# Inverting the delta rule's triangular blocks level by level: a transpose in place of the third product, even columns alone, and the last two levels on parts of the TensorE array

## The chip, the cores and the metric

The kernel runs on one core of a Trainium2 chip. The metric is the device time of one execution in microseconds (us); lower is better. It is compared with the time of the kernel before, measured on the same chip.

## The reference

One inference step of a hybrid decoder layer for a prompt of 512 tokens and 8 sample tokens, model width 1024. A mixer (short gated convolution, Conformer convolution, gated DeltaNet with 4 heads of 128) is followed by a hierarchical mixture of 32 experts. The change lies in the gated delta rule of the prompt. Cut to that part:

```python
G = jnp.cumsum(gb, axis=-1)
diff = G[..., :, None] - G[..., None, :]
kk = jnp.einsum('nbhid,nbhjd->nbhij', kb, kb)
a_mat = bb[..., :, None] * kk * jnp.exp(jnp.where(strict, diff, -jnp.inf))
rhs = jnp.concatenate([vb * bb[..., None], kb * (bb * jnp.exp(G))[..., None]], axis=-1)
sol = lax.linalg.triangular_solve(a_mat, rhs, left_side=True, lower=True, unit_diagonal=True)
u, w = sol[..., :DV], sol[..., DV:]
...
v_new = u_c - jnp.einsum('bhck,bhkv->bhcv', w_c, s)
o_c = jnp.einsum('bhck,bhkv->bhcv', qd_c, s) + jnp.einsum('bhij,bhjv->bhiv', qk_c, v_new)
s = s * gl_c[..., None, None] + jnp.einsum('bhck,bhcv->bhkv', kd_c, v_new)
```

The kernel uses chunks of 128 tokens, so each head has four unit lower triangular matrices of 128x128 to invert.

## The kernel before, in words

All engines are programmed by hand, each with its own stream of instructions, and meet only at semaphores. The stages follow each other: input projection in split fp32 (L1899), the convolutions and gates beside it, the delta rule (about 198 to 326 us), output projection (L2086), routing, 32 experts whose weights (3 MB each) are fetched into four slots (L570 to L573, multiplied at L2255), and the final sum and norm. Three of the weight slots lie where the delta rule keeps its tiles and the convolved q, k and v; their loads are issued on SP after the delta rule's results.

The delta rule runs in two halves, `hp` = 0 and 1, with two heads each, `z` = 0 and 1. A head has four banks of PSUM from B = 4z: `ps[:, B]` to `ps[:, B + 3]`, a bank holding four 128x128 blocks, one to a chunk. `XX[z][:, 0]` holds X, the inverse so far (lower triangular), and `XX[z][:, 1]` its transpose. `AT` is the transposed matrix. The inverse doubles its diagonal blocks level by level: at level n (1 to 6, `LEVELS` is 7) blocks of m = 2^n are joined in pairs. VectorE masks from `AT` the part that joins them, `BT` (L1559, two buffers, made one level ahead). TensorE forms the first product t = BT^T X in bank B + 2 (L2035), ScalarE copies it to `t1` (L888, 128x512), TensorE forms X t in bank B and its transpose, t^T X^T, in bank B + 1 (L2042, L2043; at level 6 only the latter), and VectorE subtracts both banks from X and its transpose in one instruction (L1581, 128x1024). `four_products` (L1992) issues four matmuls of 128x128 by 128 columns; each fp32 matmul shows as two passes with a weight load each.

The order on TensorE within a level: first product of z = 0, of z = 1, then the work of `beside_level`, then the products that close the level for z = 0 and z = 1. The first product of the next level waits for the subtraction (`X_ready`) of its head. Beside the levels stand, on all engines, pieces of other work: in the first half the layer norm of mixer B (L1492 and the reciprocals L1497 on VectorE, L847 and L851 on ScalarE, L1975 on TensorE), in the second the step of the sample tokens (L1988, six small products a level; L1980, L1981) and the norm's rest (L1508, L1511, L1516). On VectorE the order is: masks of the next level, work beside the level, the two subtractions; on ScalarE: the two copies of t, then its work beside the level.

Ahead of level 1, VectorE makes X transposed from the identity and level 0's mask (L1551), TensorE turns it (L2027), and ScalarE copies the turned blocks to X (L884). After level 6 TensorE multiplies X transposed by the scaled keys (L1994, `kbG`), and the recurrence over the four chunks follows (L2055 to L2070).

Of the kernel before, what the change touches and what calls it, by code (L numbers as in the profile page):

```python
# [18 lines left out]
ALU = mybir.AluOpType  # L19
ACT = mybir.ActivationFunctionType  # L20
# [5 lines left out]
P = 128  # L26
# [4 lines left out]
TT = SEQ // P  # L31
# [20 lines left out]
NOWHERE = 1 << 20  # L52
SPLIT = 3
LEVELS = 7


QKV = [8, 9, 10, 11, 0, 1, 4, 5, 2, 3, 6, 7]
# [63 lines left out]
def build(nc, A, R):  # L121

    with ExitStack() as ctx:
# [17 lines left out]
        def sem(name):  # L141
            return ctx.enter_context(nc.semaphore(name))
# [7 lines left out]
        ps = ctx.enter_context(nc.psum_tensor("ps", [P, 8, 512], F32))  # L150
# [8 lines left out]
        x = keep("x", [P, NT, D])  # L159
# [95 lines left out]
        t1 = [delta(f"t1{z}", four) for z in range(2)]  # L255
# [7 lines left out]
        AT = [delta(f"AT{z}", four) for z in range(2)]  # L263
        att = [delta(f"att{z}", four) for z in range(2)]
        BT = [[delta(f"BT{z}{s}", four) for s in range(2)] for z in range(2)]
        XX = [delta(f"XX{z}", [P, 2, TT, P]) for z in range(2)]
# [23 lines left out]
        one, two = (route(n, [P, NT, NE]) for n in ("one", "two"))  # L290
# [94 lines left out]
        def both(z, n, each=1):  # L385


            turns, rest = divmod(n - 1, each)
            return (2 * turns + z) * each + rest + 1

        def pair(name):
# [2 lines left out]
        spread, eG_ready, D_ready, DT_ready = sem("spread"), sem("eG_ready"), sem("D_ready"), sem("DT_ready")  # L394
        kb_ready, scored, rows_done, A_ready, rows_scaled = (
            sem("kb_ready"), sem("scored"), sem("rows_done"), sem("A_ready"), sem("rows_scaled"))
        XT0_ready, X0_done, X0_ready, BT_ready, T1_done, T1_ready, T2_done, X_ready = (
            sem("XT0_ready"), sem("X0_done"), sem("X0_ready"), sem("BT_ready"), sem("T1_done"), sem("T1_ready"),
            sem("T2_done"), sem("X_ready"))
        wT_done, wT_ready, vn_done, vn_ready, S_done, S_ready, o_done, o_ready = (  # L400
            sem("wT_done"), sem("wT_ready"), sem("vn_done"), sem("vn_ready"), sem("S_done"), sem("S_ready"),
            sem("o_done"), sem("o_ready"))
# [271 lines left out]
        def _(act):  # L674
# [192 lines left out]
            for hp in range(2):  # L867
# [12 lines left out]
                        copy(DT[z][:, i, :], DT[z][:, i, :], ACT.Exp, bias=nG[:, i, h:h + 1]).then_inc(DT_ready, 1)  # L880
                    copy(kds[:, 0:TT, h], gdif[:, 0:TT, h], ACT.Exp).then_inc(DT_ready, 1)
                for z, h, B in pairs:
                    act.wait_ge(X0_done, both(z, hp + 1))
                    copy(XX[z][:, 0].rearrange("p a b -> p (a b)"), ps[:, B + 2, :], ACT.Copy).then_inc(X0_ready, 1)  # L884
                for n in range(1, LEVELS):
                    for z, h, B in pairs:
                        act.wait_ge(T1_done, both(z, (LEVELS - 1) * hp + n))
                        copy(t1[z][:, :, :].rearrange("p a b -> p (a b)"), ps[:, B + 2, :], ACT.Copy).then_inc(T1_ready, 1)  # L888
                    beside_level(hp, n)
                for z, h, B in pairs:  # L890
                    act.wait_ge(wT_done, both(z, hp + 1))
# [367 lines left out]
        def _(vec):  # L1259
# [274 lines left out]
            for hp in range(2):  # L1534
# [34 lines left out]
                    tt(vb[z][:, :, :], bank(B + 1), bcast(sc3[:, 0:TT, h], P), ALU.mult).then_inc(rows_scaled, 1)  # L1569
                for n in range(1, LEVELS):  # L1570
                    for z, h, B in pairs:
                        if n < LEVELS - 1:
                            mask_level(z, n + 1)
                    beside_level(hp, n)
                    for z, h, B in pairs:
                        vec.wait_ge(T2_done, both(z, (LEVELS - 1) * hp + n))
                        if n < LEVELS - 1:
                            xx, new = XX[z][:, :, :, :].rearrange("p x a b -> p x (a b)"), ps[:, B:B + 2, :]
                        else:
                            xx, new = XX[z][:, 1].rearrange("p a b -> p (a b)"), ps[:, B + 1, :]  # L1580
                        tt(xx, xx, new, ALU.subtract).then_inc(X_ready, 1)  # L1581
                for i in range(TT):
                    if hp == 1 and i == 2:
                        step_samples()
# [252 lines left out]
        def _(pe):  # L1837
# [154 lines left out]
            def four_products(bank, left, right, **flags):  # L1992
                for i in range(TT):
                    last = mm(ps[:, bank, i * P:(i + 1) * P], left(i), right(i), start=True, stop=True)  # L1994
                return last

            for hp in range(2):
# [26 lines left out]
                for z, h, B in pairs:  # L2024
                    pe.wait_ge(XT0_ready, both(z, hp + 1))
                    for i in range(TT):
                        last = turn(ps[:, B + 2, i * P:(i + 1) * P], XX[z][:, 1, i, :], ident)  # L2027
                    last.then_inc(X0_done, 1)
                for n in range(1, LEVELS):
                    for z, h, B in pairs:  # L2030
                        before = (LEVELS - 1) * hp + n
                        pe.wait_ge(BT_ready, both(z, before))
                        pe.wait_ge(X0_ready, both(z, hp + 1))
                        if n > 1:
                            pe.wait_ge(X_ready, both(z, before - 1))  # L2035
                        four_products(B + 2, lambda i: BT[z][n % 2][:, i, :], lambda i: XX[z][:, 0, i, :]).then_inc(T1_done, 1)
                    beside_level(hp, n)
                    for z, h, B in pairs:
                        pe.wait_ge(T1_ready, both(z, before))
                        if n == 1:  # L2040
                            pe.wait_ge(rows_scaled, both(z, 3 * hp + 3, 3))
                        if n < LEVELS - 1:  # L2042
                            four_products(B, lambda i: XX[z][:, 1, i, :], lambda i: t1[z][:, i, :])  # L2043
                        four_products(B + 1, lambda i: t1[z][:, i, :], lambda i: XX[z][:, 1, i, :]).then_inc(T2_done, 1)
                for z, h, B in pairs:
                    pe.wait_ge(X_ready, both(z, (LEVELS - 1) * (hp + 1)))
                    four_products(B + 2, lambda i: kbG[z][:, i, :], lambda i: XX[z][:, 1, i, :]).then_inc(wT_done, 1)
# [363 lines left out]
```

## Time and profile before

| | us |
|---|---|
| profiled execution, span from the first to the last instruction | 720.5 |
| runs: median of 3 (lowest, highest) | 720.27 (718.51, 724.18) |
| TensorE busy in the span | 644.8 (89%) |
| VectorE / ScalarE / GpSimd busy | 355.3 / 200.9 / 129.0 |
| mean granted TensorE clock | 0.971 of 2.4 GHz |

No other time is given for the profiled execution; its span stands 0.2 us above the median of the runs. PE is TensorE's matmul, PEld its weight loads, DVE VectorE, ACT ScalarE, POOL GpSimd. A busy TensorE isn't one at its peak, since matmuls are pipelined: the time from one start to the next (the pitch) tells more than the length of one.

### The profile page before, as it was taken

The numbers are of one execution on the slowest core, as the hardware profiler recorded it, in microseconds if no ns is written. First come the engines' busy times: TensorE is split into PE (matmuls) and PEld (weight loads), VectorE is DVE, ScalarE is ACT, GpSimd is POOL, SyncE is SP. The second block draws the span as 40 slices with busy tenths as digits, with TensorE's granted clock in tenths as the row PEclk, the third lists the DMA queues.
The fourth block names the chain that finished last, engine by engine and source line by source line (L and its number), as shares of the span: only waits on it lengthen the run. The fifth ranks groups of instructions, "written<-read, shape, count | busy, mean of one in ns | idle before, by whom it ended". The sixth has DMA issues, their size and how long they took to land.

```text
span 720.5 us, 12831 instructions
## 1 busy us (share of the span) xinstructions
PE 644.8 (89%) x4674; PEld 463.6 (64%) x4675; DVE 355.3 (49%) x705; ACT 200.9 (28%) x419; POOL 129.0 (18%) x226
## 2 busy tenths in 40 slices
PE   5998999999979998999999999787887799789885
PEld 4998998889869888894455655343343455455431
DVE  4657686879987748645765551111111112111237
ACT  6464366531432351234021201111111111101114
POOL 0010010200530010040011235311122223223110
PEclk9999999999989999999999979999999999999996
DMA  9232333233090000005961168999999999989836
GB/s 280 64 90 60 87 88 88 60 89 71 6 365 10 1 1 1 2 1 190 346 210 58 65 253 310 411 411 413 416 415 414 407 409 412 415 347 395 323 108 268
DMA packets 74792, 150.60 MB, mean 209 GB/s; under 512 B 14964, under 2 KB 51144, under 8 KB 66543
## 3 DMA queue, kind: packets, MB, share of 16 engines
q1 hardware_dynamic: 69167, 141.28, 53.1%
q0 software_dynamic: 5568, 8.54, 3.3%
q8 instruction: 38, 0.62, 0.4%
q14 instruction: 19, 0.16, 0.1%
HBM read 140.90 MB, written 18.20 MB: 221 GB/s over the span
## 4 chain that ended last, share of the span: by engine, by line
PE 68%; DMA 18%; DVE 8%; issue 2%; ACT 2%; SPq 0%; POOLq 0%; DVEq 0%; POOL 0%; ACTq 0%
PE ps L1899 21%; DMA wd<-w_down 17%; PE ps L2255 14%; PE ps L1994 8%; PE ps L2086 7%; DVE XX L1581 2%; PE ps L2207 2%; PE ps L2277 1%; PE ps L2296 1%; PE ps L2176 1%; PE ps L1912 1%; PE ps L1848 1%; DMA yk<-expert_rows 1%; PE ps L1988 1%; PE ps L2064 1%
## 5 line engine op out<-in xcount | busy, mean ns | idle before, releaser
L2255 PE MATMUL ps<-gu,xT 128*64 128x256 f32 x992 | 123.0, 392 | 35.2 <-DMA wd<-w_down 32.2
L1899 PE MATMUL ps<-hhi,whi 128*128 128x256 f32 (+1 forms) x416 | 121.1, 291 | 3.4 <-DVE wlo L1281 1.8
L2255 PEld LDWEIGHTS ps<-gu,xT 128*64 128x64 f32 x992 | 68.8, 139 | 85.4 <-issue 36.8
L1899 PE MATMUL ps<-hlo,whi 128*128 128x256 f32 (+1 forms) x416 | 118.8, 286 | 0.0
L1899 PE MATMUL ps<-hhi,wlo 128*128 128x256 f32 (+1 forms) x416 | 118.8, 286 | 0.0
L1760 DVE SCALAR_TENSOR_TENSOR gact<-gth,ps 128x128 f32<-128x128 f32 x32 | 9.2, 288 | 156.5 <-ACT gth L1013 156.5
L1899 PEld LDWEIGHTS ps<-hhi,whi 128*128 128x128 f32 x416 | 79.7, 192 | 7.9 <-issue 4.6
L1899 PEld LDWEIGHTS ps<-hhi,wlo 128*128 128x128 f32 x416 | 80.1, 192 | 0.0
L1899 PEld LDWEIGHTS ps<-hlo,whi 128*128 128x128 f32 x416 | 79.8, 192 | 0.0
L2255 PE MATMUL ps<-wd,aT 128*64 128x512 f32 x248 | 59.4, 600 | 0.0
L2086 PE MATMUL ps<-wout,yT 128*128 128x512 f32 x128 | 59.1, 602 | 0.0
L1204 POOL DMA_INDIRECT expert_rows<-ysb,scur x32 | 32.4, 1012 | 148.0 <-DVE ysb L1795 147.1
L1017 ACT ACTIVATE aT<-ps 128x128 f32<-128x128 f32 x32 | 8.9, 277 | 132.3 <-PE ps L2337 132.3
L1795 DVE COPY ysb<-ps 128x512 f32<-128x512 f32 x32 | 22.1, 692 | 46.2 <-PE ps L2255 46.2
L1375 DVE SCALAR_TENSOR_TENSOR yT<-ub,parab,yT 128x512 f32<-128x512 f32 x60 | 42.0, 747 | 0.2
L1581 DVE TENSOR_TENSOR XX<-XX,ps 128x1024 f32<-128x1024 f32 (+1 forms) x24 | 27.0, 1130 | 24.6 <-PE ps L1994 24.6
L2086 PEld LDWEIGHTS ps<-wout,yT 128*128 128x128 f32 x128 | 22.9, 190 | 23.4 <-issue 22.7
L1399 DVE SCALAR_TENSOR_TENSOR acc<-raw,parq,acc 128x544 f32<-128x544 f32 x36 | 28.5, 793 | 8.4 <-ACT acc L807 7.4
L1281 DVE TENSOR_TENSOR wlo<-wraw,whi 128x1024 fp32r<-128x1024 f32 x26 | 31.6, 1220 | 1.7 <-ACT whi L696 1.5
L2255 PEld LDWEIGHTS ps<-wd,aT 128*64 128x64 f32 x248 | 16.2, 136 | 22.7 <-issue 20.8
L1994 PE MATMUL ps<-XX,BT 128*128 128x128 f32 x192 | 26.1, 281 | 5.0 <-DVE XX L1581 5.0
L888 ACT ACTIVATE t<-ps 128x512 f32<-128x512 f32 x24 | 14.3, 597 | 57.9 <-PE ps L1994 57.9
(405 smaller groups left out, 979.9 us busy)
## 6 DMA issues: line engine op xcount, KB each, us to landing
gu<-w_gate SPq DMA_DIRECT2D x31, 1024.0 KB, 11.3
gu<-w_up SPq DMA_DIRECT2D x31, 1024.0 KB, 14.4
wd<-w_down SPq DMA_DIRECT2D x31, 1024.0 KB, 17.2
wraw<-w_in SPq DMA_DIRECT2D x26, 512.0 KB, 3.8
wout<-w_out SPq DMA_DIRECT2D x1, 4096.0 KB
yk<-expert_rows SPq DMA_DIRECT2D x8, 512.0 KB, 6.9
x<-x_prompt SPq DMA_DIRECT2D x4, 512.0 KB, 7.1
s<-state_delta SPq DMA_DIRECT2D x4, 512.0 KB, 6.2
```

Source lines behind the costliest of these rows:

```text
L888: copy(t1[z][:, :, :].rearrange("p a b -> p (a b)"), ps[:, B + 2, :], ACT.Copy).then_inc(T1_ready, 1)
L1204: nc.gpsimd.indirect_dma_start(out=yd, out_offset=bass.IndirectOffsetOnAxis(ap=scur[u][:, 0:1], axis=0), in_=ysb[u][:, :], in_offset=None, ...
L1281: nc.vector.tensor_tensor(wlo[s][:, :, :], wraw[s][:, :, :], whi[s][:, :, :], ALU.subtract).then_inc(w_lo, 1)
L1375: ins = stt(out=y, in0=tap, scalar=parab[:, t, j:j + 1], in1=y, op0=ALU.mult, op1=ALU.add)
L1399: ins = stt(out=a[:, :], in0=r[:, j:j + CV], scalar=parq[:, QKV[m], j:j + 1], in1=a[:, :], op0=ALU.mult, op1=ALU.add)
L1581: tt(xx, xx, new, ALU.subtract).then_inc(X_ready, 1)
L1795: nc.vector.tensor_copy(ysb[u][:, :], ps[:, 4 + u % 2, :]).then_inc(y_ready, 1)
L1899: last = mm(ps[:, 2 * (n % 2) + half, 0:hi - lo], weights[:, c, :], h[:, c, lo:hi], start=c == 0 and j == 0, stop=c == KT - 1 and j == len ...
L1994: last = mm(ps[:, bank, i * P:(i + 1) * P], left(i), right(i), start=True, stop=True)
L2086: last = mm(ps[:, 2 * (i % 2) + half, :], yT[:, k, tokens(ORDER[i])], wout[:, k, half * 512:(half + 1) * 512], start=k == 0, stop=k == KT - 1)
L2207: mm(ps[:, 3, :], ones, cst[:, C_ID:C_ID + 512], start=True, stop=True)
L2255: last = mm(ps[g * CAP:(g + 1) * CAP, bank, 0:width], left(c), right(c, g), start=c == 0, stop=c == steps - 1)
```

## The change

The third product of a level goes. In its place TensorE turns X (four transposes a head) in levels 2 to 5, and ScalarE copies the odd blocks of the turned X into X transposed. In levels 1 to 4 (`WIDE` is 4) both products have only the columns of the even blocks, 64 of 128 a chunk, with weights of 128x128 as before; the copy of t and the subtraction have 128x256. In levels 5 and 6 the products take from `AT` and X only the blocks that take part, on 32x32 and 64x64 parts of the array, so these levels need no mask; level 5's subtraction is three instructions of 32 partitions by 128, level 6's one of 64 by 256.

```diff
+WIDE = 4
...
+        def blocks(ap, n, odd):
+            axes = "p a b -> p (a b)" if len(ap.shape) == 3 else "p b -> p b"
+            return ap.rearrange(axes).rearrange("p (b two m) -> p b two m", two=2, m=1 << n)[:, :, odd, :]
...
                 for z, h, B in pairs:
-                    act.wait_ge(X0_done, both(z, hp + 1))
-                    copy(XX[z][:, 0].rearrange("p a b -> p (a b)"), ps[:, B + 2, :], ACT.Copy).then_inc(X0_ready, 1)
+                    act.wait_ge(X_turned, both(z, (WIDE + 1) * hp + 1))
+                    copy(XX[z][:, 0].rearrange("p a b -> p (a b)"), ps[:, B + 2, :], ACT.Copy).then_inc(X_evac, 1)
                 for n in range(1, LEVELS):
                     for z, h, B in pairs:
                         act.wait_ge(T1_done, both(z, (LEVELS - 1) * hp + n))
-                        copy(t1[z][:, :, :].rearrange("p a b -> p (a b)"), ps[:, B + 2, :], ACT.Copy).then_inc(T1_ready, 1)
+                        r, width = (slice(P // 2, P) if n == LEVELS - 1 else slice(0, P)), (P if n == WIDE + 1 else 2 * P)
+                        copy(t1[z][r, :, :].rearrange("p a b -> p (a b)")[:, 0:width], ps[r, B + 2, 0:width], ACT.Copy).then_inc(
+                            T1_ready, 1)
+                        if 2 <= n <= WIDE + 1:
+                            act.wait_ge(X_turned, both(z, (WIDE + 1) * hp + n))
+                            copy(blocks(XX[z][:, 1], n - 1, 1), blocks(ps[:, B + 1, :], n - 1, 1), ACT.Copy).then_inc(X_evac, 1)
                     beside_level(hp, n)
...
                     for z, h, B in pairs:
-                        if n < LEVELS - 1:
+                        if n < WIDE:
                             mask_level(z, n + 1)
                     beside_level(hp, n)
                     for z, h, B in pairs:
                         vec.wait_ge(T2_done, both(z, (LEVELS - 1) * hp + n))
-                        if n < LEVELS - 1:
-                            xx, new = XX[z][:, :, :, :].rearrange("p x a b -> p x (a b)"), ps[:, B:B + 2, :]
+                        if n <= WIDE:
+                            xx = blocks(XX[z][:, 0], n, 0)
+                            ins = tt(xx, xx, ps[:, B, 0:2 * P].rearrange("p (b m) -> p b m", m=1 << n), ALU.subtract)
                         else:
-                            xx, new = XX[z][:, 1].rearrange("p a b -> p (a b)"), ps[:, B + 1, :]
-                        tt(xx, xx, new, ALU.subtract).then_inc(X_ready, 1)
+                            m = 1 << n
+                            if n == WIDE + 1:
+                                xx = XX[z][m:2 * m, 0, :, 0:m]
+                                tt(xx, xx, ps[m:2 * m, B, 0:TT * m].rearrange("p (a b) -> p a b", b=m), ALU.subtract)
+                            for r in range(0, P, 2 * m):
+                                xx = XX[z][r:r + m, 1, :, r + m:r + 2 * m]
+                                ins = tt(xx, xx, ps[r:r + m, B + 1, 0:TT * m].rearrange("p (a b) -> p a b", b=m), ALU.subtract)
+                        ins.then_inc(X_ready, 1)
...
+                def first_product(z, B, n):
+                    m = 1 << n
+                    for i in range(TT):
+                        if n <= WIDE:
+                            last = mm(ps[:, B + 2, i * P // 2:(i + 1) * P // 2].rearrange("p (b m) -> p b m", m=m), BT[z][n % 2][:, i, :],
+                                      blocks(XX[z][:, 0, i, :], n, 0), start=True, stop=True)
+                        else:
+                            for r in range(0, P, 2 * m):
+                                last = mm(ps[r + m:r + 2 * m, B + 2, i * m:(i + 1) * m], AT[z][r:r + m, i, r + m:r + 2 * m],
+                                          XX[z][r:r + m, 0, i, r:r + m], start=True, stop=True)
+                    return last
+                def second_product(z, B, n):
+                    m = 1 << n
+                    t = t1[z][:, :, :].rearrange("p a b -> p (a b)")
+                    for i in range(TT):
+                        if n <= WIDE:
+                            last = mm(ps[:, B, i * P // 2:(i + 1) * P // 2], XX[z][:, 1, i, :], t[:, i * P // 2:(i + 1) * P // 2],
+                                      start=True, stop=True)
+                        else:
+                            if n == WIDE + 1:
+                                mm(ps[m:2 * m, B, i * m:(i + 1) * m], XX[z][m:2 * m, 1, i, m:2 * m], t[m:2 * m, i * m:(i + 1) * m],
+                                   start=True, stop=True)
+                            for r in range(0, P, 2 * m):
+                                last = mm(ps[r:r + m, B + 1, i * m:(i + 1) * m], t[r + m:r + 2 * m, i * m:(i + 1) * m],
+                                          XX[z][r + m:r + 2 * m, 1, i, r + m:r + 2 * m], start=True, stop=True)
+                    return last
                 for n in range(1, LEVELS):
...
                     for z, h, B in pairs:
-                        pe.wait_ge(BT_ready, both(z, before))
-                        pe.wait_ge(X0_ready, both(z, hp + 1))
+                        if n <= WIDE:
+                            pe.wait_ge(BT_ready, both(z, WIDE * hp + n))
+                        pe.wait_ge(X_evac, both(z, (WIDE + 1) * hp + 1))
                         if n > 1:
                             pe.wait_ge(X_ready, both(z, before - 1))
-                        four_products(B + 2, lambda i: BT[z][n % 2][:, i, :], lambda i: XX[z][:, 0, i, :]).then_inc(T1_done, 1)
+                        first_product(z, B, n).then_inc(T1_done, 1)
+                        if 2 <= n <= WIDE + 1:
+                            for i in range(TT):
+                                last = turn(ps[:, B + 1, i * P:(i + 1) * P], XX[z][:, 0, i, :], ident)
+                            last.then_inc(X_turned, 1)
                     beside_level(hp, n)
                     for z, h, B in pairs:
                         pe.wait_ge(T1_ready, both(z, before))
                         if n == 1:
                             pe.wait_ge(rows_scaled, both(z, 3 * hp + 3, 3))
-                        if n < LEVELS - 1:
-                            four_products(B, lambda i: XX[z][:, 1, i, :], lambda i: t1[z][:, i, :])
-                        four_products(B + 1, lambda i: t1[z][:, i, :], lambda i: XX[z][:, 1, i, :]).then_inc(T2_done, 1)
+                        if 2 <= n <= WIDE + 1:
+                            pe.wait_ge(X_evac, both(z, (WIDE + 1) * hp + n))
+                        second_product(z, B, n).then_inc(T2_done, 1)
```

## Rows read from the trace of the kernel before

**Rows 1.** The page's chain that ended last: shares of the span by line

```profile
PE ps L1899 21%; DMA wd<-w_down 17%; PE ps L2255 14%; PE ps L1994 8%; PE ps L2086 7%; DVE XX L1581 2%; PE ps L2207 2%; PE ps L2277 1%; PE ps L2296 1%; PE ps L2176 1%; PE ps L1912 1%; PE ps L1848 1%; DMA yk<-expert_rows 1%; PE ps L1988 1%; PE ps L2064 1%
```

**Rows 2.** Timeline (start us, us, engine, line, out<-in): level starts and the two consumers

```profile
220.64 2.26 PE L1994 MATMUL ps<-XX,BT 128*128 128x128 f32 x16 [0.31 <-DVE XX L1581]
...
240.28 1.06 PE L1994 MATMUL ps<-XX,BT 128*128 128x128 f32 x8
...
250.77 2.10 PE L1994 MATMUL ps<-XX,kbG 128*128 128x128 f32 x16
...
302.56 1.06 PE L1994 MATMUL ps<-XX,BT 128*128 128x128 f32 x8
...
314.83 2.05 PE L1994 MATMUL ps<-XX,kbG 128*128 128x128 f32 x16
```

**Rows 3.** Timeline of the first half: masks, work beside, and one turn of the level

```profile
218.08 1.28 DVE L1559 TENSOR_TENSOR BT<-AT,cst 128x512 f32<-128x512 f32 x2
...
222.75 1.43 DVE L1492 SCALAR_TENSOR_TENSOR yT<-ps,yT 128x260 f32<-128x260 f32 x4
...
239.38 1.06 PE L1994 MATMUL ps<-XX,t 128*128 128x128 f32 x8
...
240.48 1.22 DVE L1581 TENSOR_TENSOR XX<-XX,ps 128x1024 f32<-128x1024 f32 x1 [0.56 <-PE ps L1994]
...
241.81 0.97 PEld L1994 LDWEIGHTS ps<-XX,BT 128*128 128x128 f32 x8 [0.67 <-issue]
```

**Rows 4.** Timeline: products beside the levels, 260 and 2 columns wide

```profile
228.84 1.92 PE L1975 MATMUL ps<-bsq,cst 128*128 128x260 f32 x8
...
290.09 1.42 PEld L1988 LDWEIGHTS ps<-kq,s 128*128 128x128 f32 x12
```

**Rows 5.** Timeline: four turns of 128x128

```profile
268.89 0.60 PE L2021 MATMUL ps<-cst,cv 128*128 128x128 f32 x4
```

**Rows 6.** Groups by form, 196 to 420 us (count | busy us, mean ns | idle)

```profile
L1581 DVE TENSOR_TENSOR XX<-XX,ps 128x1024 f32<-128x1024 f32 x20 | 24.2, 1219 | 21.0 <-PE ps L1994 21.0
...
L1650 DVE SCALAR_TENSOR_TENSOR h2row<-x,rstd,g2b 128x1024 f32<-128x1024 f32 x4 | 8.0, 2007 | 0.1
...
L1497 DVE RECIPROCAL bsq<-bsq 128x260 f32<-128x260 f32 x2 | 3.5, 1772 | 0.0
...
L1581 DVE TENSOR_TENSOR XX<-XX,ps 128x512 f32<-128x512 f32 x4 | 2.8, 689 | 3.6 <-PE ps L1994 3.6
...
L914 ACT ACTIVATE srow<-ps 128x256 f32<-128x256 f32 x1 | 0.4, 374 | 0.0
```

**Rows 7.** Timeline: narrow passes; last row: line L2310, ns minimum/median/maximum

```profile
354.93 0.69 PE L2176 MATMUL ps<-wr,h2T 128*8 128x36 f32 x16
...
577.34 1.96 PE L2277 MATMUL ps<-gu,xTo 128*32 128x128 f32 x64
...
590.36 0.59 PE L2310 MATMUL ps<-cst,xo 32*128 32x32 f32 x7
...
L2310 PE MATMUL ps<-cst,xo x28: 220/222/223, 571.7 to 637.6; 32*128 32x32 f32 x28
```

**Rows 8.** Timeline, PE alone: a full turn between 64-column weights

```profile
575.20 0.33 PE L2337 MATMUL ps<-cst,gact 128*128 128x128 f32 x1
575.46 1.95 PE L2255 MATMUL ps<-gu,xT 128*64 128x256 f32 x16
```

**Rows 9.** Timeline, SP's queue: the first expert weights

```profile
327.28 0.33 SPq L570 DMA_DIRECT2D gu<-w_gate  x1
```

**Rows 10.** Windows, the experts (PE, PEld, DVE, ACT, POOL busy, PEclk, DMA, GB/s)

```profile
430.00:690.00 260.00, 221.03 (x1811) 118.55 (x1811) 43.83 (x110) 37.38 (x92) 72.77 (x115) 0.99 0.95 381
```

**Rows 11.** Windows of 3 us, busy times and granted clock

```profile
199.00:202.00 3.00, 0.14 (x1) 0.00 (x0) 3.00 (x7) 0.77 (x2) 2.71 (x5) 0.85 1.20 306
202.00:205.00 3.00, 2.16 (x10) 2.16 (x11) 2.69 (x7) 1.50 (x6) 2.69 (x3) 0.50 1.21 294
268.00:271.00 3.00, 1.92 (x18) 1.69 (x16) 2.90 (x5) 0.76 (x3) 0.00 (x0) 1.00 0.00 0
```

More of the change, by code:

```diff
@@ L396, in build @@
             sem("kb_ready"), sem("scored"), sem("rows_done"), sem("A_ready"), sem("rows_scaled"))
-        XT0_ready, X0_done, X0_ready, BT_ready, T1_done, T1_ready, T2_done, X_ready = (
-            sem("XT0_ready"), sem("X0_done"), sem("X0_ready"), sem("BT_ready"), sem("T1_done"), sem("T1_ready"),
-            sem("T2_done"), sem("X_ready"))
+        XT0_ready, BT_ready, T1_done, T1_ready, T2_done, X_ready, X_turned, X_evac = (
+            sem("XT0_ready"), sem("BT_ready"), sem("T1_done"), sem("T1_ready"),
+            sem("T2_done"), sem("X_ready"), sem("X_turned"), sem("X_evac"))
+        def blocks(ap, n, odd):
+            axes = "p a b -> p (a b)" if len(ap.shape) == 3 else "p b -> p b"
+            return ap.rearrange(axes).rearrange("p (b two m) -> p b two m", two=2, m=1 << n)[:, :, odd, :]
         wT_done, wT_ready, vn_done, vn_ready, S_done, S_ready, o_done, o_ready = (
@@ L2027, in _ @@
                         last = turn(ps[:, B + 2, i * P:(i + 1) * P], XX[z][:, 1, i, :], ident)
-                    last.then_inc(X0_done, 1)
+                    last.then_inc(X_turned, 1)
[10 more added lines that the diff above has]
+                    return last
@@ L2029, in _ @@
                 for n in range(1, LEVELS):
+                    before = (LEVELS - 1) * hp + n
                     for z, h, B in pairs:
-                        before = (LEVELS - 1) * hp + n
-                        pe.wait_ge(BT_ready, both(z, before))
-                        pe.wait_ge(X0_ready, both(z, hp + 1))
+                        if n <= WIDE:
+                            pe.wait_ge(BT_ready, both(z, WIDE * hp + n))
+                        pe.wait_ge(X_evac, both(z, (WIDE + 1) * hp + 1))
@@ L2034, in _ @@
                         if n > 1:
                             pe.wait_ge(X_ready, both(z, before - 1))
-                        four_products(B + 2, lambda i: BT[z][n % 2][:, i, :], lambda i: XX[z][:, 0, i, :]).then_inc(T1_done, 1)
+                        first_product(z, B, n).then_inc(T1_done, 1)
+                        if 2 <= n <= WIDE + 1:
+                            for i in range(TT):
+                                last = turn(ps[:, B + 1, i * P:(i + 1) * P], XX[z][:, 0, i, :], ident)
+                            last.then_inc(X_turned, 1)
```

## The prediction, made before the changed kernel ran

> **What bounds the kernel now.** I read the chain of waits by line, then the timeline of the delta-rule stage level by level, then the groups by form and the windows of the stages. In the chain [rows 1] the projection (L1899, 21%), the expert weights (DMA, 17%) and the expert products (L2255, 14%) are the large parts; the inverse, which the change touches, shows as L1994 with 8% and its subtraction L1581 with 2%. So two questions decide: how long the inverse takes, and whether all that follows starts earlier by as much.
>
> The inverse runs twice, once per half (two heads each, z=0 and z=1). Level 2 starts at 220.64 in the first half, level 5 at 240.28, and the product that consumes the inverse at 250.77; in the second half level 5 starts at 302.56 and the consumer at 314.83 [rows 2]. So levels 2 to 4 take 19.64 us in the first half, levels 5 and 6 together 10.49 and 12.27.
>
> A level is bound by TensorE, and there by weight loads. It has three products of four 128x128 blocks for each head, two passes to an fp32 block, 48 passes. Eight of them take 1.06 us with 0.28 for the last, a pitch of 0.111 [rows 3]; 48 x 0.111 = 5.33. Of the 19.64 us, 1.75 are products beside level 3 (below) and 16.0 these passes; the rest, 0.6 a level, is mainly one gap: the subtraction starts 0.04 us after the last product, lasts 1.22, and the next load follows 0.11 after it [rows 3]. Head 0's subtraction hides behind head 1's products; head 1's does not.
>
> That loads and not columns set the pitch is seen in the sample products beside the second half's levels: 128-column weights with only 2 moving columns, 12 passes, 1.42 us of loads [rows 4], about the same pitch. Halving the moving columns saves TensorE nothing while the weights keep 128 columns.
>
> **The change part by part.** *Levels 1 to 4: a product out, turns in.* Levels 2 to 4 lose 16 passes (two heads) and gain 8 turns of one pass each: four turns take 0.60 [rows 5], so they too are 0.11 apart. The new level has 2 x (8 + 4 + 8) = 40 slots, 4.44 us. The products beside the levels stay.
>
> Is anything now later than TensorE? The subtraction shrinks from 1024 to 256 elements a partition. Its two forms, 1219 ns at 1024 and 689 at 512 [rows 6], give 1.035 ns an element and 159 fixed: 0.42 us. ScalarE's copies (of t, and the new one of the turned odd blocks) have 128x256, 0.374 by L914 [rows 6]. From head 0's last load to its next first product the chain is 0.11 (load to matmul) + 0.28 + 0.04 + 0.42 + 0.11 = 0.96; head 1's eight loads put that slot 9 x 0.111 = 1.0 later, so it is hidden, with 0.04 to spare. The chain over the turned copy is 0.91 against the same 1.0. Head 1 has twelve slots behind it. So the gap goes as well. VectorE's two masks (1.28) and its largest work beside a level (1.43) [rows 3] stay below 4.44.
>
> First half, levels 2 to 4: 3 x 4.44, plus eight 260-column passes beside level 3 (1.92 with the tail of the last, 1.75 in the stream [rows 4]), 15.07 instead of 19.64: gain 4.57. The second half has the same levels beside other products that stay: 4.57 again. Level 1 waits for VectorE's scalings and masks before and after; there head 0's subtraction, 1.22 before the next load, becomes 0.42: 0.8 in each half. Sum 10.7.
>
> This trace has no such strided copy. Below, it costs nothing more (0.42). Above, the one strided VectorE operation, L1650, takes 2.007 us for 1024 elements where 1.22 is the plain price [rows 6]; by that ratio the subtraction and the turned copy cost some 0.25 more each, less the slack some 0.4 a level, 3 us in all. The blocks are runs of 2 elements and more, nearer to plain rows: I take none and keep the 3 us for the range.
>
> *Levels 5 and 6 on parts of the array.* Per head, level 5 has 16 passes of 32x32 weights with 32 columns, a turn, then 24 such passes; level 6 has 8 + 8 passes of 64x64. Nearest rows: 16 passes with 8-column weights and 36 columns take 0.69, with 0.2 for the last a pitch of 0.033; 64 passes of 32-column weights take 1.96, pitch below 0.03 [rows 7]. Half of 0.111, for 64-column weights, is 0.057. The upper end is 0.111, as for full weights, and beyond it 0.222, one 32-row matmul with nothing overlapped [rows 7]. I take 0.033 and 0.057, by the rows with like columns and narrow weights.
>
> A change between tile shapes costs something: a full turn between 64-column passes starts at 575.20 and the passes go on at 575.46 [rows 8], 0.26 where the stream has 0.104. I count 0.2 a change. The Trainium skill (TensorEngine Tiling (Array Packing), Key Properties) says that changing the tiling mode drains TensorE. By a full drain (0.222 and a fresh load) an estimate is 0.3 a change, 1.2 us more over twelve, 705.7 in all; the row's 0.26 lies between, and no row shows the 32x32 mode.
>
> Timetable of the first half, from the first slot of level 5: first products and turns with four changes, 2 x 0.53 + 2 x 0.44 + 0.8 = 2.74; second products (one change, 0.79 each) end at 3.73 and 4.52. Now the subtractions come late: three instructions of 128 elements a head, 0.29 each, 0.69 with the overlap that the two masks show; they end at 4.78 and 5.57. Level 6: head 0's first product may start at 4.89, head 1's at 5.68, to 6.14; ScalarE's copies end at 6.05 and 6.88, the second products at 6.62 and 7.45. A new hindrance: the reciprocals beside levels 5 and 6, 1.77 each [rows 6], stand ahead of the subtractions in VectorE's queue. The second runs from 5.5 to 7.25, so head 0's subtraction ends near 7.6 and the consumer starts at 7.7, not 10.49: gain 2.8. The second half has 1.9 us of sample products and two more changes there, but no reciprocals: 9.8 instead of 12.27, gain 2.5. Sum 5.3.
>
> *What follows.* No transfer starts by the clock. The first expert weights are issued at 327.28, after the delta rule's outputs [rows 9]; the experts' stage has its DMA engines 95% busy [rows 10], with all its loads behind that start. So the gain passes on. Total 10.7 + 5.3 = 16.0 us of the profiled span of 720.5, which stands 0.2 above the median of the runs: 704.5.
>
> **The rivals.** *A: small passes are dearer.* On the path lie 104 of them a half (80 in level 5, 24 in level 6). The 32-row turns of L2310 stand 0.061 apart (7 in 0.59) [rows 7]; at that pitch 4.7 us are lost, 709.2. At 0.08 it is 713, at 0.111 719.6. For it: two passes of one block follow each other on one small tile. Against: 0.033 just so, with 8-column weights. The Trainium skill (TensorE: Matmul & The Clock Gate, Back-to-back issue gap) gives a floor of about 25 ns for small matmuls, but about 62 where each is decoded in firmware. By the 62 an estimate is 709.5; the pitches below 0.04 of this trace speak for the other floor.
>
> *B, the other side: no overlap between small passes.* If a small weight load waits for the matmul before it, each pass costs 0.222, and 2 x (80 x 0.189 + 24 x 0.165) = 38 us are added: 743, slower. It decides from a pitch of 0.115, where the gain is used up. For it: no row has tiles of 32 rows and 32 columns with two-pass products. Against: [rows 7] again.
>
> *C: narrow columns do pay.* With 64-column passes at half the pitch, levels 2 to 4 would be bound by the copy and the subtraction, near 3.05 us instead of 4.44: 8.3 us more, 696. The 2-column row stands against it.
>
> *D: the clock falls.* After a pause (TensorE 0.14 of 3 us busy) the granted clock went to 0.85 and then 0.50, 1.2 GHz of 2.4, while TensorE worked again; with 1.92 of 3 us busy it stayed at 1.00 [rows 11]. A stretch of 5 us at half clock in each half, in levels 5 and 6, loses 5 us: 709.5. It would take 32 us at half clock to lose all 16.
>
> *E: the gain isn't passed on*, the expert weights landing as late as before: 720.5. The order of issue speaks against it.
>
> **How the numbers follow.** Forecast 0.66 (704.5, to 707.5 with strided prices), A 0.11, B 0.04, C 0.06, D 0.08, E 0.05. Under 713 is faster by over 1%, about what a measurement of this kernel tells from no change: forecast, C, D but for 0.01, half of A, 0.85. Within 1%: E and the rest of A, 0.10. Slower: B and a long D, 0.05. The range goes from C (696) to A at a pitch of 0.085 (714).
>
> **What would show it.** Right: first products of levels 2 and 4 some 4.45 us from those of the next level in the first half; their passes 0.11 apart though they have 64 columns; subtractions at 0.42 and turned copies at 0.37; 32x32 passes near 0.033 apart; granted clock 1.00 throughout; the consumer 8.2 us earlier in the first half and 16 in the second; the first expert weights issued near 311. Wrong: small passes over 0.08 apart, a subtraction that ends after the other head's products, or an experts' stage longer by what the inverse gave.

## The result, and the profile after

The changed kernel is slower, by 0.9%: 727.54 us, median of 17 runs (723.42 to 730.36), beside 720.32 (17 runs, 718.51 to 724.18) for the kernel before on the same chip; the ratio is 1.0086 [1.0070, 1.0102]. The forecast was 704.5, its range 696 to 714. Medians are of all runs; ratios, here and below, leave out runs more than 1.5% above the fastest run of the same kernel. The profiled execution has a span of 725.3 us and a mean granted clock of 0.920, where it was 0.971; in all 17 runs it lay between 0.913 and 0.932.

The page shows the place. Its slices are 18.1 us; in three of them, from 272 to 326 us, the granted clock is about half. Those are the levels of the second half.

```profile
PEclk9999999999989885559999979988999999999998
```

The level starts (timeline of TensorE; compare [rows 2], level 2 at 220.64, level 5 at 240.28 and 302.56, consumers at 250.77 and 314.83). First level 1 of the second half before, then the changed kernel, its level 1 of the second half third:

```profile
271.85 2.05 PE L1994 MATMUL ps<-XX,BT 128*128 128x128 f32 x16
```

```profile
218.71 1.08 PE L2052 MATMUL ps<-XX,BT 128*128 128x64 f32 x8 [0.46 <-DVE XX L1590]
...
233.63 0.44 PE L2056 MATMUL ps<-XX,AT 32*32 32x32 f32 x16
...
263.61 2.50 PE L2052 MATMUL ps<-XX,BT 128*128 128x64 f32 x16
...
271.88 1.92 PE L2052 MATMUL ps<-XX,BT 128*128 128x64 f32 x8
...
305.84 0.64 PE L2056 MATMUL ps<-XX,AT 32*32 32x32 f32 x16
...
317.89 3.78 PE L2012 MATMUL ps<-XX,kbG 128*128 128x128 f32 x16
```

In the first half level 5 starts 6.7 us earlier than before, its consumer 9.9 earlier (240.90); 1.1 us of that is there before level 1 starts (211.70 instead of 212.83). The second half begins 8.2 us earlier (level 1 at 263.61 instead of 271.85) and its consumer comes 3.1 us *later*: from level 1 to the consumer it takes 54.3 us instead of 43.0. Levels 2 to 4 alone take 33.96 (271.88 to 305.84), in the first half 14.92. The same eight passes take 1.08 us there and 1.92 here.

Windows of the second half (columns as in [rows 11]):

```profile
262.00:265.00 3.00, 1.99 (x16) 1.81 (x17) 2.97 (x6) 1.15 (x3) 0.00 (x0) 0.99 0.01 3
265.00:268.00 3.00, 3.00 (x16) 3.00 (x16) 3.00 (x6) 0.52 (x2) 0.00 (x0) 0.50 0.00 0
...
292.00:295.00 3.00, 3.00 (x16) 3.00 (x16) 0.42 (x1) 0.00 (x0) 0.00 (x0) 0.50 0.00 0
...
319.00:322.00 3.00, 3.00 (x16) 3.00 (x16) 0.00 (x0) 0.89 (x2) 3.00 (x3) 0.50 0.00 0
322.00:325.00 3.00, 3.00 (x21) 2.60 (x21) 0.58 (x2) 1.22 (x5) 1.86 (x1) 0.84 0.00 0
```

The granted clock is at its lower level, 1.2 GHz, from about 265 to 323, some 58 us, with TensorE busy for 3.00 of 3 us in most windows. It came down during level 1 and went up again near 323, behind the 128-column products of the consumer and the first of the recurrence. The first expert weights are issued at 332.26 instead of 327.28 [rows 9], 5.0 later, and the span ends 4.8 later.

### The profile page after: what moved, and what is told of

It reads as the page before. It is cut to its first block, busy times and chain, and to the rows that moved or that the text cites. A ratio compares the mean times of both kernels' runs of the same rounds, so it can differ in the third digit from the quotient of the medians.

```text
span 725.3 us, 12863 instructions
## 1 busy us (share of the span) xinstructions
PE 659.7 (91%) x4674; PEld 474.5 (65%) x4675; DVE 335.0 (46%) x705; ACT 201.7 (28%) x435; POOL 129.3 (18%) x226
## 4 chain that ended last, share of the span: by engine, by line
PE 73%; DMA 16%; DVE 6%; ACT 2%; issue 2%; POOLq 0%; DVEq 0%; SPq 0%; POOL 0%; ACTq 0%
PE ps L1917 21%; PE ps L2308 16%; DMA wd<-w_down 14%; PE ps L2139 7%; PE ps L2052 2%; PE ps L2066 2%; PE ps L2006 2%; PE ps L2012 2%; PE ps L2260 2%; PE ps L2330 1%; PE ps L1866 1%; PE ps L2088 1%; PE ps L2349 1%; PE ps L1930 1%; PE ps L2229 1%
## 5 line engine op out<-in xcount | busy, mean ns | idle before, releaser
L2308 PE MATMUL ps<-gu,xT 128*64 128x256 f32 x992 | 130.0, 409 | 28.6 <-DMA wd<-w_down 25.7
L2308 PEld LDWEIGHTS ps<-gu,xT 128*64 128x64 f32 x992 | 71.9, 145 | 81.9 <-issue 34.1
L702 ACT ACTIVATE whi<-wraw 128x1024 fp32r<-128x1024 f32 x26 | 27.3, 1051 | 0.2 <-DMA wraw<-w_in 0.2
L1079 POOL COPY stq<-raw 128x3 f32<-128x3 f32 x12 | 5.1, 429 | 120.6 <-ACT raw L774 120.6
L1024 ACT ACTIVATE gth<-ps 128x128 f32<-128x128 f32 x32 | 8.9, 278 | 54.9 <-PE ps L2308 54.9
## 6 DMA issues: line engine op xcount, KB each, us to landing
gu<-w_up SPq DMA_DIRECT2D x31, 1024.0 KB, 13.8
```

Of the source, the lines that this page charges most:

```text
L702: copy(whi[n % WSLOTS][:, :, :], wraw[n % WSLOTS][:, :, :], ACT.Copy).then_inc(w_hi, 1)
L2308: last = mm(ps[g * CAP:(g + 1) * CAP, bank, 0:width], left(c), right(c, g), start=c == 0, stop=c == steps - 1)
```

## The experiments

Twelve kernels ran. Unless said otherwise an edit is to the changed kernel; times are medians, with the ratio to the kernel before on the same chip.

**All columns back.** In levels 1 to 4 both products get all 128 columns, and with them ScalarE's copy of t 512 instead of 256; turns and tiles stay.

```diff
-... mm(ps[:, B + 2, i*P//2:(i+1)*P//2]..., BT[z][n % 2][:, i, :], blocks(XX[z][:, 0, i, :], n, 0), ...)
+... mm(ps[:, B + 2, i*P:(i+1)*P], BT[z][n % 2][:, i, :], XX[z][:, 0, i, :], ...)
-... mm(ps[:, B, i*P//2:(i+1)*P//2], XX[z][:, 1, i, :], t[:, i*P//2:(i+1)*P//2], ...)
+... mm(ps[:, B, i*P:(i+1)*P], XX[z][:, 1, i, :], t[:, i*P:(i+1)*P], ...)
```

> Levels 1 to 4 have all 128 columns again in both products (the copy of t 128x512, the subtraction the even blocks alone); the turns and the small tiles stay. Theory C (passes with half the columns let the clock fall and keep it down): the granted clock stays at 1.00 through levels 1 to 4 of the second half, from its level 2 to its level 5 pass about 18 us instead of the changed kernel's 34, a fall remains in levels 5 and 6; 705 to 712 us. Theory P (the waits and 2-column sample products of level 1 in the second half let it fall, the columns matter little): it falls at the same place, 724 to 730 us. Theory T (the small tiles are what lowers it): the second half is as in the changed kernel, 724 to 730.

Measured: 708.18 us (705.74 to 710.98, 4 runs), ratio 0.9801 [0.9749, 0.9854]. More arithmetic, 19 us less. The mean granted clock was 0.950 to 0.965 in these 4 runs, 0.913 to 0.932 in the 17 of the change. Windows of this kernel, and its second half's level 1, level 2, level 5 and consumer:

```profile
265.00:268.00 3.00, 3.00 (x28) 2.86 (x26) 3.00 (x6) 1.79 (x3) 0.00 (x0) 1.00 0.03 8
...
280.00:283.00 3.00, 3.00 (x30) 3.00 (x28) 1.76 (x4) 2.01 (x7) 0.00 (x0) 1.00 0.00 0
...
298.00:301.00 3.00, 3.00 (x22) 2.88 (x22) 0.83 (x2) 0.00 (x0) 2.96 (x2) 0.50 0.00 0
```

```profile
265.14 2.05 PE L2052 MATMUL ps<-XX,BT 128*128 128x128 f32 x16
...
272.45 1.13 PE L2052 MATMUL ps<-XX,BT 128*128 128x128 f32 x8 [0.70 <-DVE XX L1590]
...
290.70 0.44 PE L2055 MATMUL ps<-XX,AT 32*32 32x32 f32 x16
...
299.53 3.78 PE L2012 MATMUL ps<-XX,kbG 128*128 128x128 f32 x16
```

Levels 2 to 4 of the second half take 18.25 us instead of 33.96, at full clock. Theory C stands so far. In the first half, where the changed kernel kept its clock too, the same three levels take 15.26 (220.06 to 235.32) with full columns and 14.92 with half: half the columns are worth 0.1 us a level. What remains is a fall behind level 5 in each half, some 7 us long; in the second half the consumer's 16 passes take 3.78 us instead of the 2.05 of [rows 2].

**Wide work in level 1.** Two matmuls of 512 columns, read by nobody, behind the sample products of level 1 in the second half.

> The changed kernel with two matmuls of 512 columns more, whose result nobody reads, behind the sample products of level 1 in the second half, where TensorE waits. Theory P: the clock stays at 1.00 from there to level 5 and the second half is some 15 us shorter; 709 to 714 us. Theory C: it falls all the same within levels 1 to 4, a little later; 722 to 731 us.

Measured: 726.1 us (719.31 to 737.11, 10 runs), ratio 1.0053 [1.0020, 1.0087].

```profile
268.00:271.00 3.00, 3.00 (x5) 1.45 (x6) 2.00 (x6) 0.00 (x0) 0.00 (x0) 0.50 0.00 0
271.00:274.00 3.00, 3.00 (x25) 2.63 (x25) 1.05 (x3) 0.00 (x0) 0.00 (x0) 0.95 0.00 0
...
277.00:280.00 3.00, 3.00 (x20) 3.00 (x21) 0.42 (x1) 0.00 (x0) 0.00 (x0) 0.68 0.00 0
280.00:283.00 3.00, 3.00 (x16) 3.00 (x16) 1.89 (x4) 0.18 (x1) 0.00 (x0) 0.50 0.00 0
```

With the wide work (from 268.03) the clock comes back, near 271; during level 2, without a pause, it falls again, near 278, and stays down to 319. So level 1's wait is not the cause: theory P falls.

**The tiles, taken apart from the columns.** First the change with levels 5 and 6 as they were before; then the kernel before with levels 5 and 6 alone on tiles.

> Levels 5 and 6 as in the kernel before (full blocks, third product, masks, subtraction of 1024), levels 1 to 4 as changed. Theory T: no fall of the clock in either half; 710 to 714 us. Theory C: no fall in the first half, the second half falls in its level 1 as the changed kernel does and is back at 1.00 some 5 us after the full columns of level 5 begin; 722 to 732 us. Theory P: as C.

Measured: 727.49 us (724.84 to 731.37, 8 runs), ratio 1.0085 [1.0055, 1.0115], the time of the change. The clock falls with no small tile anywhere, from 268 to 309 us, into level 5, which starts at 306.06 and has 128 columns again here:

```profile
268.00:271.00 3.00, 2.84 (x14) 2.77 (x14) 3.00 (x6) 0.00 (x0) 0.00 (x0) 0.50 0.00 0
...
304.00:307.00 3.00, 3.00 (x15) 3.00 (x15) 1.11 (x3) 0.00 (x0) 0.00 (x0) 0.50 0.00 0
307.00:310.00 3.00, 3.00 (x21) 3.00 (x20) 2.15 (x4) 1.11 (x3) 0.00 (x0) 0.70 0.00 0
```

> The kernel before with only levels 5 and 6 on parts of the array. Theories C and T: levels 1 to 4 as before at 1.00 in both halves; the clock falls in levels 5 and 6 or just behind them in both halves and is back some 5 to 8 us later in the recurrence, which gives back what the shorter levels gain: 716 to 722 us. Without any fall it would be 715.

Measured: 722.22 us (718.85 to 724.15, 10 runs), ratio 0.9987 [0.9962, 1.0011]: no difference. Behind the tiles the clock is at half from 243 to 250 in the first half and from 301 to 312 in the second, which works against what they save; the first consumer takes 3.78 us.

**Full columns without tiles.** This undoes both; the turns and the smaller subtraction are left.

> Both products of levels 1 to 4 with all 128 columns, and levels 5 and 6 as before the change: what is left is the turn in place of the third product and the smaller subtraction. Theory C (64-column passes let the clock fall): granted clock 1.00 through both inverses and their consumers, the consumers 4.5 to 5 us earlier than before in the first half and 9 to 10 in the second, near 246 and 305; 711 (708 to 713). Theory T (the small tiles bring their own gain beside the full columns): slower than the 708.2 of full columns with tiles by 4 us and more, 712 to 714; if the clock that falls behind the tiles takes their gain back, within 3 us of it.

Measured: 711.56 us (710.01 to 715.39, 4 runs), ratio 0.9834 [0.9803, 0.9865]. As theory C has it, the clock is 1.00 in every window from 208 to 328 us; consumers at 244.22 and 303.15. Against full columns with tiles (0.9801) the intervals overlap: that the tiles bring 3 us is likely, not shown.

**One product wide, the other narrow.** Two kernels that stream equally many columns a level.

> The first product of levels 1 to 4 with all 128 columns, read in a row, the second with 64; the copy of t takes the even blocks out. Theory S (what lets the clock fall is the first product's moving operand, read in strided blocks, not the number of columns): clock 1.00 through levels 1 to 4 of the second half, 707 to 709. Theory C (the number of columns): between full columns and the change, the same in this kernel as in the one with the second product full; a fall that may be shorter than 58 us, second half's levels 2 to 5 between 18.3 and 34 us, 708 to 727.

Measured: 716.43 us (714.52 to 722.13, 9 runs), ratio 0.9925 [0.9895, 0.9954].

> The first product of levels 1 to 4 with 64 columns in strided blocks, the second with all 128 of t (its odd blocks are filled once, at level 1, for 0.4 us more of copies, and their products are read by nobody). Theory S: the clock falls as in the change, second half's levels 2 to 5 near 34 us, 724 to 729. Theory C: as the kernel with the first product full, within 3 us of its time.

Measured: 707.91 us (707.0 to 709.24, 3 runs), ratio 0.9793 [0.9763, 0.9823]. Both theories fall. The strided first product alone doesn't keep the clock down, since with it (and a wide second product) the clock comes back; and equal columns don't give equal clocks. With the first product wide and the second narrow the clock goes up and down through levels 1 to 4:

```profile
274.00:277.00 3.00, 3.00 (x16) 3.00 (x16) 2.07 (x4) 0.78 (x2) 0.00 (x0) 0.50 0.00 0
277.00:280.00 3.00, 3.00 (x25) 2.89 (x25) 0.00 (x0) 0.78 (x2) 0.00 (x0) 0.93 0.00 0
280.00:283.00 3.00, 3.00 (x19) 3.00 (x19) 0.84 (x3) 0.00 (x0) 0.00 (x0) 0.64 0.00 0
283.00:286.00 3.00, 3.00 (x16) 3.00 (x15) 2.12 (x4) 0.77 (x2) 0.00 (x0) 0.50 0.00 0
```

With the second wide it falls in level 1, is back after some 7 us, and holds to level 5:

```profile
265.00:268.00 3.00, 3.00 (x15) 3.00 (x16) 3.00 (x6) 0.09 (x1) 0.00 (x0) 0.50 0.00 0
268.00:271.00 3.00, 3.00 (x17) 3.00 (x17) 1.89 (x8) 0.00 (x0) 0.00 (x0) 0.54 0.00 0
271.00:274.00 3.00, 3.00 (x28) 2.89 (x28) 2.43 (x4) 1.57 (x4) 0.00 (x0) 1.00 0.00 0
```

The two also differ in how ScalarE copies t and in the stride of the first product's columns; what differs on TensorE beside that is the order. In the kernel that flickers, the 12 two-column sample passes are followed at once by 16 passes of 64 columns; in the one that holds, each eight narrow passes have four full turns behind them and the samples have 16 wide passes. That the order is the reason is not shown. It led to the next two kernels.

**The sample products.** Only the second half has them. First, all 64 of their passes moved to level 6:

```diff
-                    for j in range(6 * (n - 1), min(6 * n, H * NS)):
+                    for j in range(H * NS if n == LEVELS - 1 else 0):
```

> The change as it is, with 64 columns, but all 64 two-column passes of the sample products of the second half moved from beside levels 1 to 6 to beside level 6. Theory R (what lets the clock fall and stay down is a long row of passes with few columns: 12 two-column passes followed by 16 of 64 columns in each level of the second half; the first half has no two-column passes): clock 1.00 in levels 2 to 4 of the second half, their three levels in 13 to 14 us instead of 34, a fall only at level 6 where the 64 passes stand (7 to 14 us): 706 to 714. Theory C (the 64-column passes alone do it): the clock falls at level 1 or 2 of the second half as in the change and stays down: 722 to 729.

Measured: 724.06 us (718.65 to 734.03, 9 runs), ratio 1.0024 [0.9997, 1.0051]. Between the two theories: the clock falls at level 1 as in the change, without a sample product, but comes back at the end of level 3, where the passes have 64 columns still.

```profile
283.00:286.00 3.00, 3.00 (x16) 3.00 (x16) 1.48 (x3) 0.77 (x2) 0.00 (x0) 0.50 0.00 0
286.00:289.00 3.00, 3.00 (x27) 3.00 (x25) 0.81 (x2) 1.04 (x5) 0.00 (x0) 0.89 0.00 0
289.00:292.00 3.00, 3.00 (x31) 3.00 (x29) 0.04 (x1) 1.92 (x5) 0.00 (x0) 1.00 0.00 0
```

Levels 2 to 4 take 20.7 us (272.16 to 292.86) instead of 34.0; 7.8 of the 13.3 us saved are the 36 sample passes that no longer stand there (2.72, 2.56 and 2.56 in the change). The saving goes into the moved passes, which take 13.8 us at half clock in level 6. Then the samples in their place, but wide:

```diff
-... mm(ps[:, 3, 2*j:2*j + 2], s0[:, j // NS, j % NS, :], kq[:, j // NS, j % NS, :], ...)
+... mm(ps[:, 3, 2*j:2*H*NS], s0[:, j // NS, j % NS, :], kq[...].rearrange("p a b c -> p (a b c)")[:, 2*j:2*H*NS], ...)
```

> The change as it is, with 64 columns, and the sample products of the second half where they were, but each with all columns from its own to the last (64 to 54 at level 1, 52 to 42 at level 2, 28 to 18 at level 4, not 2); the columns that a later product owns are written again by it, so the result is the same and the number of passes too. Theory R2 (the two-column passes keep the clock down in levels 2 to 4, the 64-column passes alone do not): the clock may fall at level 1 but comes back before level 4, levels 2 to 5 of the second half in 18 to 26 us: 710 to 720. Theory C2 (the 64-column passes keep it down, the samples' columns matter little): 30 us and more for these levels, clock 0.50 through level 4: 723 to 729.

Measured: 720.48 us, 11 runs in two groups: six from 715.23 to 720.48 (mean granted clock 0.931 to 0.942) and five from 726.58 to 731.24 (0.916 to 0.923); the ratio of the lower group is 0.9955 [0.9921, 0.9990]. The profiled execution is one of the upper group. In its second half the clock is at 1.2 GHz from 269 to 327 us, and levels 2 to 4 take 33.96 us, as in the change, with sample passes of 64 to 28 columns: there the two-column passes were not needed to keep the clock down, as C2 has it. Its first half, where nothing differs from the change, fell too, from 218 to 231, in levels 2 and 3, and came back during the 260-column passes beside level 3 (windows of TensorE alone: PE busy, PEclk, DMA, GB/s):

```profile
223.00:226.00 3.00, 3.00 (x16) 0.50 0.02 5
...
229.00:232.00 3.00, 3.00 (x13) 0.58 0.00 0
232.00:235.00 3.00, 3.00 (x27) 1.00 0.00 0
...
283.00:286.00 3.00, 3.00 (x16) 0.50 0.00 0
```

What the clock does in the lower group no trace shows; between R2 and C2 the kernel does not decide.

**Holding the clock in levels 5 and 6.** On the kernel with full columns, wide matmuls that nobody reads, six and five, then two, then one a half.

```diff
+                def fill(count):
+                    for _ in range(count):
+                        mm(ps[:, 7, :], ones, cst[:, C_ID:C_ID + 512], start=True, stop=True)
```

> Full columns in levels 1 to 4, small tiles in levels 5 and 6, and matmuls of 512 columns whose result nobody reads (0.43 us each at full clock) in the pauses of levels 5 and 6: 6 in the first half, 5 in the second. Theory K (the fall behind levels 5 and 6 comes from their pauses and small passes, and wide work in the pauses holds the clock): granted clock 1.00 from level 5 to the recurrence in both halves, the consumer's 16 passes in 1.9 to 2.1 us instead of 3.6 to 3.8, each half some 2 us shorter: 704 (702 to 706). Theory L (the small passes themselves let it fall, or the pause before the recurrence does): a fall of the same length stays, 708 to 711.

Measured: 708.54 us (707.66 to 712.14, 5 runs), ratio 0.9802 [0.9776, 0.9828]. The clock is 1.00 from level 5 to the recurrence in both halves and the consumer takes 1.95 us, as theory K has it; the time is that of L. A wide matmul is two passes, 1.0 us and not the 0.43 expected:

```profile
235.79 1.98 PE L2078 MATMUL ps<-cst 128*128 128x512 f32 x4
237.70 1.14 PE L2055 MATMUL ps<-XX,AT 64*64 64x64 f32 x16
238.77 1.98 PE L2078 MATMUL ps<-cst 128*128 128x512 f32 x4
240.69 1.14 PE L2071 MATMUL ps<-XX,t 64*64 64x64 f32 x16
241.76 1.12 PE L2078 MATMUL ps<-cst 128*128 128x512 f32 x2
```

From the first half's level 5 to its consumer it is 10.34 us (232.38 to 242.72); without filler, the clock falling, 7.26 (235.32 to 242.58): 3.1 us paid, and the consumer in 1.95 instead of 3.59. To the recurrence it is 12.12 us (232.38 to 244.50) instead of 10.68 (235.32 to 246.00). This trace also shows a short fall with full columns, 3.4 us in levels 1 and 2 of the second half (columns as in the last windows):

```profile
268.00:271.00 3.00, 2.34 (x14) 0.66 0.00 0
271.00:274.00 3.00, 3.00 (x22) 0.77 0.00 0
274.00:277.00 3.00, 3.00 (x27) 1.00 0.00 0
```

> Full columns in levels 1 to 4, small tiles in levels 5 and 6, and of the wide matmuls only two a half: one behind level 5's second products, in the pause of 0.73 to 0.82 us before level 6, one beside level 6. A wide matmul measured 0.50 us. Theory K2 (two are enough to keep the clock, and they fill pauses): granted clock 1.00 through levels 5 and 6, the consumer's 16 passes in 1.95 us and not 3.78, level 5 to recurrence 9.3 to 10 us in the first half instead of 10.8: 703 to 706. Theory M (what the clock gives, the filler takes): the time stays at 707 to 709 whatever the clock does.

Measured: 710.01 us (702.82 to 712.16, 6 runs), ratio 0.9835 [0.9798, 0.9871]. The clock held in the profiled first half, not in the second (at half from 293 to 307). A wide matmul is again two passes, some 1.0 us, where the expectation took 0.50 for it. Where the clock held, the two paid: from level 5 to the recurrence 9.36 us (235.18 to 244.54) instead of 10.68. Where it fell, a wide matmul takes 2.0 us, and the same stretch 16.36 (290.14 to 306.50) instead of 12.40 (290.70 to 303.10 with full columns alone). The trace has the same short fall, 3.4 us, in levels 1 and 2 of the second half.

> The same with one wide matmul a half, behind level 5's second products. Theory K2: either the clock holds and the time is 702 to 705, or the fall of some 8 us in each half stays and the time is 707 to 709. Theory M: 707 to 709 in both cases.

Measured: 705.8 us (701.26 to 709.12, 6 runs), ratio 0.9778 [0.9749, 0.9807]. In the profiled execution the clock fell in the first half (0.50 from 241 to 244) and held in the second, where level 5 to consumer takes 7.86 us (288.96 to 296.82) and to the recurrence 9.74 instead of 12.40:

```profile
241.00:244.00 3.00, 3.00 (x15) 3.00 (x15) 0.04 (x1) 0.60 (x1) 0.00 (x0) 0.50 0.00 0
...
295.00:298.00 3.00, 2.96 (x33) 2.74 (x32) 0.83 (x2) 0.61 (x2) 1.95 (x2) 1.00 0.00 0
298.00:301.00 3.00, 2.59 (x23) 2.40 (x23) 0.58 (x2) 1.53 (x4) 3.00 (x2) 1.00 0.00 0
```

It is the lowest median, but its interval overlaps that of full columns alone (0.9749 to 0.9854): that both are faster than the kernel before, by some 2%, is shown, a difference between them is not.

## Why the prediction was wrong

**The bound: right.** Loads set the pitch: 64-column passes stand 0.111 apart at full clock (eight in 1.06, [rows 3] has 1.06 for 128 columns), and half the columns bring 0.1 us a level. Rival C is out.

**Levels 1 to 4: right in size where the clock held.** Level 1 gave 0.8 (7.81 us to level 2 before, 7.01 after), as forecast. Levels 2 to 4 took 14.92, forecast 15.07. The subtraction takes 0.42 us, as worked out, and the strided copy 0.38, so the 3 us kept for strided prices weren't needed (timeline, level 4 of the first half):

```profile
228.50 0.42 DVE L1590 TENSOR_TENSOR XX<-XX,ps 128x256 f32<-128x256 f32 x1 [3.59 <-PE ps L2066]
...
229.19 1.06 PE L2052 MATMUL ps<-XX,BT 128*128 128x64 f32 x8
...
230.08 0.61 PE L2088 MATMUL ps<-cst,XX 128*128 128x128 f32 x4
...
230.73 0.38 ACT L899 ACTIVATE XX<-ps 128x256 f32<-128x256 f32 x1
```

In the second half, with full columns and full clock, the same levels took 18.25 instead of 22.61 (279.95 to 302.56 before): 4.36, forecast 4.57.

**Levels 5 and 6: the mechanism right, the sizes too large, the agreement in part luck.** 7.27 us to the consumer in the first half (233.63 to 240.90), forecast 7.7, but with the clock at half from 238 on. In the first half of the kernel with one filler, where it held up to the consumer, the same stretch takes 6.83 (233.93 to 240.76), VectorE's subtraction coming last. The second half took 12.05 (305.84 to 317.89), forecast 9.8, at half clock throughout; with one filler and the clock held it takes 7.86. Sixteen 32x32 passes take 0.44, with 0.22 for the last a pitch of 0.015, half the 0.033 taken; 64x64 passes stand 0.061 apart at full clock (eight in 0.65 in the kernel with full columns), forecast 0.057. A change of shape costs 0.13 to 0.15 (four turns between 32x32 passes take 0.59, 0.44 in a stream), 0.2 was taken. Rivals A and B are out. The second reciprocal does stand ahead of the subtraction: it ends at 239.97, the subtraction starts at 240.00.

```profile
238.19 1.78 DVE L1508 RECIPROCAL bsq<-bsq 128x260 f32<-128x260 f32 x1
...
240.00 0.41 DVE L1598 TENSOR_TENSOR XX<-XX,ps 64x256 f32<-64x256 f32 x1
```

**What follows: right.** The gain is passed on: in the kernel with full columns the second consumer starts 15.3 us earlier than before (299.53) and the weights are issued 13.6 earlier (313.71); its profiled span is 705.5, 15.0 shorter. Rival E is out.

**The step that failed: "granted clock 1.00 throughout", and rival D, which placed its fall in levels 5 and 6, gave it "5 us at half clock in each half" and a chance of 0.08.** D's own fall came, some 7 us of the first half (0.50 from 238 to 244). But the large one came in levels 1 to 4 of the second half, which D left out: some 58 us, where D had said that 32 would take the whole gain. From level 1 to the consumer the second half takes 54.3 us, with full columns 34.4 (265.14 to 299.53): 19.9 us, about the 19.8 between the two profiled spans (725.3 and 705.5). The reason given against it was a row with 1.92 of 3 us busy at full clock [rows 11]. Those are passes of 128 columns; the change takes away columns, not busy time, and no row shown of before has the clock over a long stretch of narrow passes. "Halving the moving columns saves TensorE nothing" was right, and it should have raised the question what it costs.

That the narrow columns are the cause is shown by giving them back. In all five traces with 64 columns in both products (the change, level 1 filled, tiles undone, samples late, samples wide) the clock fell in levels 1 to 4 of the second half and was at 1.2 GHz for 20 us or more there; in the five with 128 in both (full columns, with and without tiles, and the three with filler) it held through these levels in three and fell for 3.4 us in two. Taking the tiles away or warming level 1 did not help, and the turns stand in both groups.

What else it takes is open. The two-column sample products are not shown to keep the clock down: with them moved it came back, but after some 20 us, and with them widened it stayed down as long as in the change, in an execution of that kernel's longer group. The first half has the same 64-column passes and held its clock through levels 1 to 4 in four of the five traces and lost it for some 14 us in the fifth, again the kernel with wide samples, whose first half has the change's instructions; so the instructions alone do not decide. The 260-column passes beside its levels 1 and 3 [rows 4] weren't tried apart.

## What to carry to other kernels

Where weight loads set the pitch of fp32 passes, as in these levels, narrower moving operands may save next to nothing on TensorE (here 0.1 us a level) and cost the clock (here some 20 us): keep the full width there, even if half the result is thrown away. When an edit makes passes narrower or smaller, read the granted clock in windows of the changed stretch before counting anything else, and give a fall its price: here it lasted 20 to 58 us, not the 5 in each half of rival D. One trace is not enough where the clock decides: look at the mean granted clock of every run. Filler that holds the clock has its own price; here five or six matmuls of 1.0 us in each half cost more than they gave back, one or two paid in the halves where the clock held and cost 4 us in one where it did not.

## What the runs showed of the hardware

A busy TensorE can stay at 1.2 GHz: 58 us in the change with 3.00 of 3 us busy in most windows, with passes of 64 and 2 columns and turns among them. The Trainium skill (TensorE: Matmul & The Clock Gate, Loop structure matters more than you think) makes it a matter of the loop nest, matmuls back to back or long waits between them; the passes here were back to back, and the clock stayed down.

The same instructions can have another clock in another execution: the first half's levels 2 and 3 ran at 2.4 GHz in the change and at 1.2 for some 14 us in the profiled execution of the kernel with wide samples, which does not differ from it there.

Equally many columns, divided otherwise between the two products, had another clock: with the first product wide it went up and down through levels 1 to 4 (716.43 us), with the second wide it was back after some 7 us (707.91).

Passes of 32x32 on two parts of the array in turn stand 0.015 us apart (16 in 0.44 us, 0.22 for the last). The Trainium skill (TensorE: Matmul & The Clock Gate, Back-to-back issue gap) gives an issue floor of about 25 ns for matmuls of 1 to 64 columns; these rows lie below it.
